# Attention B with the values' high and low parts in one stationary tile, the low part moved by ScalarE and added

## The edit

The values' high and low parts are stored side by side in one stationary tile per key group: 64 columns of high, 64 of low, in swapped order for the second group. One product with a 128-column tile then gives the high part's result in the unit's own 64 partitions and the low part's in the other 64, so a key block takes two products (with the high and the low part of the probabilities) where it took three; the product of both low parts is now included. ScalarE copies the low half from PSUM to the unit's partitions in SBUF (`move_low`), VectorE adds it to the high half, and then multiplies by z from SBUF. TensorE's next value products wait for the addition, no longer for the gate multiplication. The rounding of the queries (`q_hi_of`) of units 3 and later moves from VectorE, behind the maxima, to ScalarE, behind the exponentials. The diff:

```diff
@@ -1730,8 +1730,8 @@
         ks_hi = sb("ks_hi", [P, KV_B, W_S], F32R)
         ks_lo = sb("ks_lo", [P, KV_B, W_S], F32R)
         v_raw = sb("v_raw", [P, CACHED + 1, P])
-        v_hi = sb("v_hi", [P, CACHED + 1, P], F32R)
-        v_lo = sb("v_lo", [P, CACHED + 1, P], F32R)
+        v_both = sb("v_both", [P, CACHED + 1, KV_B, 2, D_B], F32R)
+        low_rows = sb("low_rows", [P, HEADS * CHUNK])
         tab = sb("tab", [P, H_B // 2, W_S])
         minus_sink = sb("minus_sink", [P, H_B // 2])
         q_raw = sb("q_raw", [P, 2, HEADS, P])
@@ -1748,6 +1748,7 @@
              "cache_in", "table_in", "sinks_turned", "cache_turned", "k_hi_made", "k_made", "keys_s_hi", "keys_s_made",
              "v_hi_made", "v_made", "q_hi_made", "q_made", "logits_done", "taken", "step", "max_made", "exp_done", "inv_made",
              "p_made", "turned", "pt_hi_made", "pt_made", "pv_done", "u_made", "padded")])
+        low_moved, summed = semaphores(nc, ctx, "b_low_moved", "b_u_summed")
         q_in = semaphores(nc, ctx, "b_q_in0", "b_q_in1")
         k_in = semaphores(nc, ctx, "b_k_in0", "b_k_in1")
         v_in = semaphores(nc, ctx, "b_v_in0", "b_v_in1")
@@ -1756,6 +1757,10 @@
         br_hi_made, br_lo_made = semaphores(nc, ctx, "b_br_hi_made", "b_br_lo_made")
         sink = s.b_sink
         block = ctx.block()
+
+        def values(kv, part, tiles):
+
+            return v_both[:, tiles, kv, kv if part == "hi" else 1 - kv, :]
 
         @block.sync
         def _(sp):
@@ -1834,8 +1839,10 @@
                     tiles = slice(0, NB)
                 else:
                     tiles = slice(NB, CACHED + 1)
-                pool.tensor_tensor(v_lo[:, tiles, :], v_raw[:, tiles, :], v_hi[:, tiles, :].bitcast(F32), ALU.subtract).then_inc(
-                    v_made, 1)
+                for kv in range(KV_B):
+                    last = pool.tensor_tensor(values(kv, "lo", tiles), v_raw[:, tiles, D_B * kv:D_B * (kv + 1)],
+                                              values(kv, "hi", tiles).bitcast(F32), ALU.subtract)
+                last.then_inc(v_made, 1)
 
             def scale(n):
                 w = shape(n)[0]
@@ -1885,9 +1892,30 @@
                                    accum_out=small[:, n % RING, 3, k:k + 1])
                 act.activation(small[:, n % RING, 2, :], small[:, n % RING, 1, :], ACT.Exp).then_inc(exp_done, 1)
 
+            def values_hi(tiles):
+                for kv in range(KV_B):
+                    last = act.copy(values(kv, "hi", tiles), v_raw[:, tiles, D_B * kv:D_B * (kv + 1)])
+                last.then_inc(v_hi_made, 1)
+
+            def move_low(n):
+                kv = units[n][1]
+                rows, low = slice(D_B * kv, D_B * (kv + 1)), slice(D_B * (1 - kv), D_B * (2 - kv))
+                act.wait_ge(pv_done, n + 1)
+                if n:
+                    act.wait_ge(summed, n)
+                act.copy(low_rows[rows, :], ps[low, 5, :]).then_inc(low_moved, 1)
+
+            def q_hi_of(n):
+                m, half = query_load(n), units[n][2]
+                act.wait_ge(q_in[m % 2], 32 * (m // 2 + 1))
+                if n >= Q_RING:
+                    act.wait_ge(logits_done, 2 * (n - Q_RING) + 2)
+                act.copy(q_pair[:, n % Q_RING, :, :], q_raw[:, m % 2, :, half * CHUNK:(half + 1) * CHUNK]).then_inc(
+                    q_hi_made, 1)
+
             def turned_hi(n):
                 if n:
-                    act.wait_ge(pv_done, n)
+                    move_low(n - 1)
                 for j, (_, r, _) in enumerate(shape(n)[1]):
                     t = first_turn[n] + j
                     act.wait_ge(turned, t + 1)
@@ -1905,7 +1933,7 @@
             gates.store(act, START - 1)
             exps(0)
             act.wait_ge(v_in[0], 16)
-            act.copy(v_hi[:, 0:NB, :], v_raw[:, 0:NB, :]).then_inc(v_hi_made, 1)
+            values_hi(slice(0, NB))
             exps(1)
             act.wait_ge(cache_turned, 1)
             act.activation(ks_hi[:, :, 0:WINDOW], ps[:, 5, 0:2 * P].rearrange("p (k t) -> p k t", k=KV_B), ACT.Copy,
@@ -1916,10 +1944,12 @@
                 if n == LATER_VALUES:
                     act.wait_ge(v_in[1], 64)
                     act.wait_ge(padded, 2)
-                    act.copy(v_hi[:, NB:CACHED + 1, :], v_raw[:, NB:CACHED + 1, :]).then_inc(v_hi_made, 1)
+                    values_hi(slice(NB, CACHED + 1))
                 turned_hi(n)
                 if n + AHEAD < len(units):
                     exps(n + AHEAD)
+                if 3 <= n + 3 < len(units):
+                    q_hi_of(n + 3)
                 if n == LATER_KEYS:
                     k_hi_of(1)
                     act.activation(ks_hi[:, :, WINDOW:W_S], k_raw[:, :, SEQ:T], ACT.Copy, scale=D_B ** -0.5).then_inc(
@@ -1927,6 +1957,7 @@
             for p in (START + len(units), START + len(units) + 1):
                 gates.store(act, p)
                 gates.split_hi(act, p)
+            move_low(len(units) - 1)
             for q in range(QUARTERS):
                 act.wait_ge(gates.w_used, QUARTERS * (len(columns) - 1) + q + 1)
                 act.wait_ge(br_in[q], 16 * (KV_B if q < 2 else 1))
@@ -1982,10 +2013,13 @@
                 b, kv, half = units[n]
                 rows = slice(D_B * kv, D_B * (kv + 1))
                 t0 = b * P + half * CHUNK
-                dve.wait_ge(pv_done, n + 1)
+                out = s.u_b[rows, :, t0:t0 + CHUNK]
+                dve.wait_ge(low_moved, n + 1)
+                dve.tensor_tensor(out, ps[rows, 5, :].rearrange("p (h t) -> p h t", h=HEADS),
+                                  low_rows[rows, :].rearrange("p (h t) -> p h t", h=HEADS), ALU.add).then_inc(summed, 1)
                 dve.wait_ge(z_in[kv], 16 * (b + 1))
-                dve.tensor_tensor(s.u_b[rows, :, t0:t0 + CHUNK], ps[rows, 5, :].rearrange("p (h t) -> p h t", h=HEADS),
-                                  z[rows, :, half * CHUNK:(half + 1) * CHUNK], ALU.mult).then_inc(u_made, 1)
+                dve.wait_ge(summed, n + 1)
+                dve.tensor_tensor(out, out, z[rows, :, half * CHUNK:(half + 1) * CHUNK], ALU.mult).then_inc(u_made, 1)
 
             def key_lo(lo, keys, hi):
                 return dve.scalar_tensor_tensor(out=lo, in0=keys, scalar=D_B ** -0.5, in1=hi.bitcast(F32),
@@ -2014,8 +2048,6 @@
                     invert_sums(n + 1)
                 if n + AHEAD < len(units):
                     maxima(n + AHEAD)
-                if n + 3 < len(units):
-                    q_hi_of(n + 3)
                 turned_lo(n)
                 if n:
                     gate(n - 1)
@@ -2068,14 +2100,13 @@
                 if n == 5:
                     pe.wait_ge(v_made, 2)
                 if n:
-                    pe.wait_ge(u_made, n)
-                kblocks = shape(n)[1]
+                    pe.wait_ge(summed, n)
+                kblocks, kv = shape(n)[1], units[n][1]
                 for j, (tile, r, _) in enumerate(kblocks):
 
-                    for v_, p_ in ((v_hi, pt_hi), (v_hi, pt_lo), (v_lo, pt_hi)):
-                        last = pe.matmul(ps[:, 5, :], v_[0:r, tile, :], p_[0:r, j, :],
-                                         start=j == 0 and v_ is v_hi and p_ is pt_hi,
-                                         stop=j == len(kblocks) - 1 and v_ is v_lo)
+                    for p_ in (pt_hi, pt_lo):
+                        last = pe.matmul(ps[:, 5, :], v_both[0:r, tile, kv, :, :].rearrange("p e d -> p (e d)"), p_[0:r, j, :],
+                                         start=j == 0 and p_ is pt_hi, stop=j == len(kblocks) - 1 and p_ is pt_lo)
                 last.then_inc(pv_done, 1)
 
             for p in range(START):
```

## What the kernel has to compute

```python
def swa_attend(q, k, v, bias, mask, sinks):
    # q (B,N,Tq,16 heads,64), k,v (B,N,Tk,2 groups,64); Tq = 64, Tk = 192
    qg = q.reshape(B, N, Tq, KV_B, G_B, D_B)
    logits = jnp.einsum('bnikgd,bnjkd->bnkgij', qg, k).astype(f32) * (D_B ** -0.5)
    logits = logits + bias.astype(f32).reshape(KV_B, G_B, Tq, Tk)
    logits = jnp.where(mask[None, :, None, None, None, :], logits, NEG)
    p = jax.nn.softmax(jnp.concatenate([logits, sink], axis=-1), axis=-1)[..., :Tk]
    o = jnp.einsum('bnkgij,bnjkd->bnikgd', p.astype(v.dtype), v)
...
yb = jnp.einsum('btc,cd->btd', ob * jax.nn.silu(zb), wb)
```

## Baseline

| | |
|---|---|
| time before, median of 3 | 3249.85 us (3244.86 to 3252.72) |
| profiled execution, its own time | 3250.35 us |
| span of the profile | 3248.5 us |
| mean granted TensorE clock | 0.978 of full speed |
| PE busy | 3092.8 us (95%) |
| PEld busy | 2949.4 us (91%) |
| DVE busy | 1319.2 us (41%) |
| ACT busy | 913.9 us (28%) |
| POOL busy | 1075.4 us (33%) |

### Its profile

One profiled execution on the slowest core, in us unless ns is written; L12 is line 12 of the kernel. 1 busy time (PEld: TensorE's weight loads), 2 busy tenths in 40 slices (PEclk: granted clock), 3 DMA queues, 4 the chain that ended last, 5 costly groups with the idle time before them and its releaser, 6 DMA issues. The chain is left out here.

```text
span 3248.5 us, 48149 instructions
## 1 busy us (share of the span) xinstructions
PE 3092.8 (95%) x17745; PEld 2949.4 (91%) x17745; DVE 1319.2 (41%) x2493; ACT 913.9 (28%) x1894; POOL 1075.4 (33%) x836
## 2 busy tenths in 40 slices
PE   6999999999999999999999899987989999899997
PEld 6999999999999999999999888877879999888776
DVE  6000553746476638920000166545873112220512
ACT  5111122121313232211111255444652111121423
POOL 1222121212222322322222397636761222133443
PEclk8999999999999999999999899998999999999999
DMA  4223233233233332322223454356535333253442
GB/s 162 66 73 83 84 91 92 64 78 78 71 88 85 95 88 72 88 78 87 75 82 89 134 160 111 92 126 149 129 98 173 125 106 108 99 210 109 137 163 106
DMA packets 431481, 341.57 MB, mean 105 GB/s; under 512 B 36640, under 2 KB 391040, under 8 KB 427824
## 3 DMA queue, kind: packets, MB, share of 16 engines
q1 hardware_dynamic: 398304, 275.97, 30.5%
q10 hardware_dynamic: 33040, 63.77, 5.9%
HBM read 264.25 MB, written 75.48 MB: 105 GB/s over the span
## 5 line engine op out<-in xcount | busy, mean ns | idle before, releaser
L471 POOL TENSOR_TENSOR w_tile_lo<-w_tile_raw,w_tile_hi 128x512 fp32r<-128x512 f32 x316 | 411.2, 1303 | 1377.0 <-ACT w_tile_hi L491 1377.0
L604 PE MATMUL banks<-h_early_hi,w_tile_hi 128*128 128x384 f32 x2496 | 639.6, 337 | 0.0
L604 PE MATMUL banks<-h_early_hi,w_tile_lo 128*128 128x384 f32 x2496 | 636.6, 336 | 0.0
L604 PE MATMUL banks<-h_early_lo,w_tile_hi 128*128 128x384 f32 x2496 | 636.3, 336 | 0.0
L491 ACT CAST w_tile_hi<-w_tile_raw 128x512 fp32r<-128x512 f32 x316 | 196.2, 621 | 1240.4 <-PE banks L604 1150.1
L604 PEld LDWEIGHTS banks<-h_early_hi,w_tile_hi 128*128 128x128 f32 x2496 | 434.7, 188 | 8.7 <-issue 0.6
L604 PEld LDWEIGHTS banks<-h_early_hi,w_tile_lo 128*128 128x128 f32 x2496 | 434.8, 188 | 0.0
L604 PEld LDWEIGHTS banks<-h_early_lo,w_tile_hi 128*128 128x128 f32 x2496 | 434.6, 188 | 0.0
L774 DVE MAX8 top<-score 128x8 f32<-128x384 f32 (+6 forms) x224 | 247.2, 1103 | 33.0 <-DVE score L777 1.1
L777 DVE MATCH_REPLACE8 score<-top,score 128x384 f32<-128x384 f32 (+6 forms) x224 | 243.0, 1085 | 0.0
L2420 POOL TENSOR_TENSOR w_tile_lo<-w_tile_raw,w_tile_hi 128x512 fp32r<-128x512 f32 x124 | 167.8, 1357 | 218.1 <-ACT w_tile_hi L2435 218.0
(11 more groups left out here) (254 smaller groups left out, 5028.7 us busy)
## 6 DMA issues: line engine op xcount, KB each, us to landing
w_tile_raw<-in_w_in SPq DMA_DIRECT2D x440, 256.0 KB, 2.9
w_tile_raw<-in_w_out SPq DMA_DIRECT2D x128, 256.0 KB, 3.1
product<-spill ACTq DMA_DIRECT2D x46, 544.0 KB, 3.3
u_b<-product SPq DMA_DIRECT2D x32, 544.0 KB, 5.2
product<-spill ACTq DMA_DIRECT2D x32, 384.0 KB, 2.5
merged<-u_b ACTq DMA_DIRECT2D x16, 544.0 KB, 7.5
x_rows<-in_x_prompt SPq DMA_DIRECT2D x8, 1024.0 KB, 5.3
b_q_raw<-product SPq DMA_DIRECT2D x32, 256.0 KB, 4.6
```

The costliest lines, as they stand in the source:

```text
L471: pool.tensor_tensor(s.w_lo[:, q, :, :], s.w_raw[:, q, :, :], s.w_hi[:, q, :, :].bitcast(F32), ALU.subtract).then_inc(lo_made, 1)
L604: last = pe.matmul(ps[0:m, 3 * slot + c, 0:w], w_[:, q, kq, 0:m], tokens, start=(k == 0 and w_ is s.w_hi and h_ is s.h_hi), stop=(k == KT ...
```

## Forecast, written ahead of the run

The prediction took a once-per-unit loop through ScalarE, GpSimd and TensorE as the bound: terms sum to 7.40 us, about 1.7 us over the present period; 28 x 1.7 = 48 us plus about 0.6 us gave 3298 us, between 3274 and 3326.

## Timing with the edit

New time over old: 1.022, so slower.

The kernel takes 3321.46 us (median of 4, 3316.74 to 3322.57) where the one before takes 3250.29 us (median of 4 runs): a ratio of 1.022, interval 1.0207 to 1.0233, or 71 us more. The profiled execution took 3322.57 us, its span is 3320.8 us, with a mean granted TensorE clock of 0.971.

The account below looks back on a forecast made before the run.

Parts of the forecast that it names:

- 28 turns of a loop: Attention B: of 34 units the last three load no query ahead, the first four are narrower; 28 x 1.7 = 48 us.
- That a loop would close: Attention B, once per unit through ScalarE, GpSimd and TensorE: 7.40 us, about 1.7 us over the present period; slower, chance 0.92.
- transposes to first cast: Loop term, from TensorE's transposes to ScalarE's first cast of the transposed probabilities: 0.69 us.
- the casts: Loop term, both of ScalarE's casts of the transposed probabilities of unit n: 1.08 us.
- exponentials: Loop term, ScalarE's exponentials of unit n+2, standing ahead of the query cast: 1.97 us.
- rounding to low part: Loop term, the query cast on ScalarE: about 0.54 us, half of the pair of casts.
- low part: Loop term, the queries' low part made on GpSimd after the query cast: 1.30 us.
- logits: Loop term, TensorE's logits of unit n+3, ahead of the value products of unit n: 0.87 us.
- four products: Loop term, the value products left on TensorE after the change, four where there were six: 0.95 us.
- That the move of the low part hides behind the transposes: ScalarE's added move per unit costs nothing in the loop; only the end of the stage gets about 0.6 us more.
- The granted clock: TensorE in attention B: a lower granted clock while it waits would add to the loop's loss; no size given.
- That TensorE sets the pace before: Attention B: if TensorE stays the limit, its 15 us (64 x 0.237) come off, 3235 us; faster, chance 0.04.

## Looking back

### Why the prediction was right, and which step of it was not

The main cause of the measured 71 us (3250.29 to 3321.46 us) is the place of the queries' rounding in ScalarE's order. In the changed kernel ScalarE rounds the queries of unit n+3 behind the transposed casts of unit n and the exponentials of unit n+2; GpSimd makes their low part from that, TensorE needs both for the logits of n+3, and these stand ahead of the value products and transposes from which ScalarE's next casts come. With the same rounding on ScalarE one place earlier, ahead of the transposed casts, and all else of the change kept, the kernel took 3249.4 us (ratio 1.0003); with the rounding back on VectorE it took 3256.2 us; and with nothing but the rounding moved behind the exponentials in the kernel before, 3337.5 us.

The forecast was 3298 us, between 3274 and 3326, slower, from 28 turns of a loop, each 1.7 us longer than the 5.71 us from unit to unit before; point by point:

- That a loop would close, and which operations it runs through: right. Forecast 7.40 us per turn, measured 7.66 us in a turn at full clock. By term, forecast and then measured as the distance of start times: transposes to first cast 0.69, 0.81; the casts 1.08, 0.96; exponentials 1.97, 1.86; rounding to low part 0.54, 0.78; low part 1.30, 1.31; logits 0.87, 0.98; four products 0.95, 0.96.
- The largest miss of a term was the rounding, sized as half of a pair of casts that overlap: alone it takes 0.61 us, and 0.17 us pass until GpSimd starts.
- That the move of the low part hides behind the transposes: nearly. In one turn of the trace it starts at 2372.50 us and takes 0.58, and the first transposed cast starts right behind it at 2373.11, 0.81 us behind the start of the transposes for 0.69 before.
- The granted clock, named in the forecast but given no time in its sum: this is the term that was mis-sized, and most of the distance between 3298 and 3321. While TensorE waits some 2.5 us per turn the clock falls in part of the units to 1.2 GHz: value products then come 0.42 us apart and not 0.23, and the turn takes 8.5 to 10 us. With idle products in that wait, the stage ran at a clock of 1.00, each turn but the first few took 7.63 to 7.67 us and the kernel 3301.6 us, 20 us less, and 4 us from the forecast. The Trainium skill has this in "TensorE: Matmul & The Clock Gate", section "HAM oscillation — how this bites in real kernels": idle gaps between groups of matmuls let the clock drop, and the next group then starts cold. The trace agrees that the clock drops in a loop with such gaps, with 0.79 to 0.93 granted in stretches of the stage against 1.00 with the wait filled. It does not agree that the next group starts cold: in one unit, whose clock fell, the logits behind the wait of 2.47 us came at the full rate, 0.11 us apart from the second on, and the products slowed only some 1.2 us after the group had begun.
- That TensorE sets the pace before, so that 64 products of 0.237 us, 15 us, would come off if the rounding did not bind: wrong, and this is the step that failed. It did not bear on the time forecast, since the 5.71 us from unit to unit are measured, whatever sets them. They were taken for TensorE's alone because TensorE looked busy for 57 of 60 us. With two products for three and nothing else changed (the low part left out) the kernel took 3241.5 us, ratio 0.9981: 6 us of the 15. Most of the rest became waiting: TensorE waited for the queries' low part 15.8 us before and 22.8 us with two products. So the chain through VectorE and GpSimd that makes that low part was nearly as slow as TensorE. Which link of it limits stays open. VectorE's cast of the queries was suspected, as it takes 1.54 us where it starts behind a GpSimd operation, and 0.42 us in the median; but with two products and the cast moved to an early place on ScalarE the kernel took 3238.4 us (0.9966), not clearly less, and TensorE still waited 22.3 us for the low part. On the long casts, the Trainium skill has in "SBUF — State Buffer", section "Who interferes with whom", that GpSimd has only a pair of ports that VectorE shares, that a cast of VectorE in one of its two-port modes takes this pair, and that whichever of the two issues first holds it for its whole instruction while the other waits. The trace agrees: one such cast began 0.02 us behind a GpSimd operation and ended 0.28 us after it. In which mode the cast ran, no run shows.
- The move and the addition were given no cost of their own. They have one: with the rounding early on ScalarE, the kernel with two products but no move and no addition took 3238.4 us (0.9966), and with both 3249.4 us (1.0003), 12 us more. So even without the loop the change gives back what the products save.

The 71 us are thus made up of two parts that the runs separate roughly, about 51 us of loop at full clock (3301.6 against 3250.3 us) and 20 us of lower clock. The kernel before had itself a clock of 0.94 in a stretch of 65 us there, against 1.00 with the wait filled, so some 4 us of the 20 (an estimate, 0.06 of 65 us) may belong to the loop instead. What the two products fewer per unit save is already taken off in the 51, since in the loop each product lies on the path: with three products per key block, the rounding in the same late place and no move, a turn at full clock took 8.0 us for 7.65, and the kernel 3337.5 us, 16 us more than the change.

### What to carry to other kernels

When an operation moves to another engine, its place in that engine's order counts before its duration: list what stands ahead of it there, and follow its result to the first consumer that those operations in turn wait for; if that closes, the sum round the loop is the new period. An engine that looks busy for 95% of a stretch may still not be its only limit: here TensorE already waited 15.8 us for the queries' low part before the change, and of 15 us of products removed 6 came off. So look at the engine's own waits, and at what else closes a ring of nearly the same period, before a saving is counted. And where the matrix engine begins to wait in every turn, leave room in the forecast for a lower clock on top of the wait; here it was 20 us beside 51.

### What the runs showed of the hardware that was not expected

Adding work made the kernel faster: 14 idle products of 256 columns per unit, a row of 1.84 us in the trace at full clock, took 20 us off (3321.5 to 3301.6 us), by holding the granted clock at 0.98 to 1.00 where it had been 0.79 to 0.93. In the changed kernel the same waits of 2.47 us stood ahead of a unit whose clock fell and of one whose clock did not, so the length of the wait alone did not decide it.

A cast of 128x512 on VectorE took from 0.41 to 1.57 us within one kernel, the long ones where a GpSimd operation had just begun. In the kernel with two products alone, the eleven that took over 1 us began 0.01 to 0.48 us behind the start of a weight split on GpSimd and, where that split has a row of its own, ended 0.28 or 0.29 us behind its end, so a cast that began later was shorter by as much. Where the cast began 0.02 us ahead of the split, it took 0.41 or 0.42 us, and the split, in a row of its own, 1.52 to 1.56 us instead of 1.28. On ScalarE the same cast took 0.60 to 0.61 us in all its 31 executions. Instructions of the cast on VectorE in the kernel with two products alone (count, shortest, median and longest in ns, first and last start):

```profile
L1945 DVE CAST b_q_stacked<-b_q_raw x34: 411/417/1567, 2201.7 to 2399.0; 128x512 fp32r<-128x512 f32 x34
```

The same view of the rounding on ScalarE in the changed kernel:

```profile
L1913 ACT CAST b_q_stacked<-b_q_raw x31: 602/607/613, 2225.9 to 2475.9; 128x512 fp32r<-128x512 f32 x31
```
